# Where the norms of a decoder layer's MLP are applied, summed and written out, on eight Trainium2 cores

**Profile.** The page is one execution under the profiler, slowest core; times in us unless marked ns, Lnnn a source line. Parts: engine busy times, 40 slices in busy tenths (PEclk is TensorE's granted clock), DMA queues, the critical chain, the costliest instruction groups (busy, mean ns, idle before and its releaser), DMA issues. The chain is left out here.

```text
span 1000.3 us, 15512 instructions; the slowest of 8 cores (990.0 to 1000.3 us)
## 1 busy us (share of the span) xinstructions
PE 884.0 (88%) x6301; PEld 820.0 (82%) x6301; DVE 426.6 (43%) x711; ACT 371.2 (37%) x625; POOL 189.7 (19%) x234
## 2 busy tenths in 40 slices
PE   4999999999999999972649998967788799999994
PEld 4999789889999999971638997854467599999994
DVE  5443133252101021232548884655653556663322
ACT  5563121031213123230137763444453455543320
POOL 3872000000000000000335660020302032210013
PEclk9899999999999999985758999977788899999997
DMA  7533535566324254245899604638316244555421
GB/s 213 177 91 110 135 72 144 141 134 175 103 76 145 76 138 154 83 135 155 199 276 282 166 1 89 224 118 288 146 66 190 85 168 169 179 200 171 169 85 44
DMA packets 87943, 144.34 MB, mean 144 GB/s; under 512 B 33398, under 2 KB 73440, under 8 KB 79168
## 3 DMA queue, kind: packets, MB, share of 16 engines
q1 hardware_dynamic: 77216, 121.81, 41.8%
q0 software_dynamic: 1296, 14.16, 4.0%
q10 hardware_dynamic: 9360, 7.38, 2.7%
HBM read 114.09 MB, written 35.50 MB: 150 GB/s over the span
## 5 line engine op out<-in xcount | busy, mean ns | idle before, releaser
L588 PE MATMUL pj_PP<-pj_WH,pj_XH 128*128 128x384 f32 (+2 forms) x568 | 178.2, 314 | 12.5 <-DVE pj_XL L482 12.5
L590 PE MATMUL pj_PP<-pj_WH,pj_XL 128*128 128x384 f32 (+2 forms) x568 | 178.1, 314 | 0.0
L589 PE MATMUL pj_PP<-pj_WL,pj_XH 128*128 128x384 f32 (+2 forms) x568 | 176.8, 311 | 0.0
L475 DVE SCALAR_TENSOR_TENSOR pj_WL<-pj_WR,pj_g_pre,pj_WH 128x384 fp32r<-128x384 f32 (+2 forms) x88 | 44.9, 577 | 181.4 <-ACT pj_WH L381 175.7
L588 PEld LDWEIGHTS pj_PP<-pj_WH,pj_XH 128*128 128x128 f32 x568 | 108.6, 191 | 13.1 <-DVE pj_WL L475 7.0
L560 PE MATMUL pj_PP<-pj_XH,pj_WH 128*128 128x512 f32 (+2 forms) x320 | 108.4, 339 | 7.1 <-DVE pj_WL L475 7.1
L589 PEld LDWEIGHTS pj_PP<-pj_WL,pj_XH 128*128 128x128 f32 x568 | 108.5, 191 | 0.0
L590 PEld LDWEIGHTS pj_PP<-pj_WH,pj_XL 128*128 128x128 f32 x568 | 108.3, 191 | 0.0
L562 PE MATMUL pj_PP<-pj_XH,pj_WL 128*128 128x512 f32 (+2 forms) x320 | 107.9, 337 | 0.0
L561 PE MATMUL pj_PP<-pj_XL,pj_WH 128*128 128x512 f32 (+2 forms) x320 | 107.7, 337 | 0.0
L2384 DVE TENSOR_TENSOR ml_WL<-ml_WR,ml_WH 128x2048 fp32r<-128x2048 f32 x35 | 80.0, 2287 | 63.4 <-ACT ml_WH L2328 63.4
(11 more groups left out here) (391 smaller groups left out, 1708.6 us busy)
## 6 DMA issues: line engine op xcount, KB each, us to landing
ml_WR<-in_w_up SPq DMA_DIRECT2D x16, 1024.0 KB, 4.7
ml_WR<-in_w_down SPq DMA_DIRECT2D x16, 1024.0 KB, 4.8
pj_XR<-in_x_turned ACTq DMA_DIRECT2D x7, 1024.0 KB, 8.0
pc_K<-scratch_kX SPq DMA_DIRECT2D x12, 512.0 KB, 15.7
pb_K<-scratch_kX SPq DMA_DIRECT2D x12, 512.0 KB, 9.2
scratch_kX<-pj_KH SPq DMA_DIRECT2D x18, 256.0 KB, 3.4
scratch_kX<-pj_KL SPq DMA_DIRECT2D x18, 256.0 KB, 3.9
ml_WR<-in_w_out SPq DMA_DIRECT2D x4, 1024.0 KB, 8.1
```

The source lines that it names most:

```text
L475: dve.scalar_tensor_tensor(out=part(WL, s, k, 0, n), in0=part(WR, s, k, 0, n), scalar=g_pre[:, k:k + 1], in1=part(WH, s, k, 0, n).bitcast( ...
L588: pe.matmul(out, XH[:, k, x], hi, start=(k == 0), stop=False)
L589: pe.matmul(out, XH[:, k, x], lo, start=False, stop=False)
L590: return pe.matmul(out, XL[:, k, x], hi, start=False, stop=(k == KD - 1))
```

**Old kernel.**

- median of 3 runs: 1009.92 us (1007.18 to 1032.12)
- the profiled execution's own time: 1002.0 us
- its span, slowest core (core 4): 1000.3 us
- spans of the eight cores: 990.0 to 1000.3 us
- PE busy: 884.0 us, 88%
- DVE busy: 426.6 us, 43%
- ACT busy: 371.2 us, 37%
- POOL busy: 189.7 us, 19%
- projection: 0 to about 454 us
- mixers: about 454 to 744 us
- MLP phase: 744.5 us to the end

**Task.**

```python
def rmsnorm(x, g):
    r = lax.rsqrt(jnp.mean(x32 * x32, axis=-1, keepdims=True) + RMS_EPS)
    return x32 * r * g

h = rmsnorm(x, g_pre_mix)
...                                   # projection of h; three mixers; merge
x = x + rmsnorm(mixed @ w_out, g_post_mix)
u = jax.nn.relu(rmsnorm(x, g_pre_mlp) @ w_up)
x = x + rmsnorm(jnp.square(u) @ w_down, g_post_mlp)
```

**Change tried.**

- In the MLP phase the second root is no longer applied to the input of `w_up`. ACT makes the high part of `X1` times gain directly, DVE the low part in the same loop that updates `X1`. PE runs the first four up units side by side, one input tile after the other (`grown_together`), and makes the second norm's totals after them. The root is applied where the units are drained: DVE now takes relu and multiplies by the root in one instruction from PSUM, in place of ACT's relu.
- ACT squares a unit for the norms straight from PSUM and copies it with the gain as scale. POOL adds the first seven squared tiles one by one into the first (`added`), and PE makes two totals for each norm in place of eight, none of them between units.
- The final norm is two wide multiplications and three wide additions on DVE, none on POOL, and three DMAs, one of them from ACT's queue.
- The gains come laid out by partition, in one DMA at the head of the MLP phase and one in the projection.
- In the projection `WH` and `WL` are one tensor each, and the last three stages are placed so that the load of kA waits for the end of qB, as that of qA does, and follows it in SP's queue.

Three places of the order, before and now.

The diff, cut:

```diff
--- before.py
+++ after.py
 WIDE = 384
+TAIL_PLACES = {"oA": (0, 512), "qA": (256, 0), "kA": (512, 256)}
...
+        def place(x, s):
+
+            if STAGES[s][0] in TAIL_PLACES:
+                return KD * TAIL_PLACES[STAGES[s][0]][x is not WH]
+            return KD * WIDE * ((s % 2) if x is WH else (1 - s % 2))
+
...
-                sp.wait_ge(mm_ok, end_of[s - 2] + 1)
-                sp.dma_start(WR[s % 2][:, 0:KD * n], A[f"w_{STAGES[s][0]}"]).then_inc(w_in[s % 2], 16)
+                first = place(WR, s)
+                sp.wait_ge(mm_ok, end_of[min(s - 2, len(STAGES) - 4)] + 1)
+                sp.dma_start(WR[:, first:first + KD * n], A[f"w_{STAGES[s][0]}"]).then_inc(w_in[s % 2] if s < len(STAGES) - 1 else last_w_in, 16)
...
-                if u in end_of and end_of.index(u) + 2 < len(STAGES):
+                if u in end_of and end_of.index(u) + 3 < len(STAGES):
                     weights(end_of.index(u) + 2)
+                if u == end_of[-4]:
+                    weights(len(STAGES) - 1)
...
-            act.dma_start(g_pre[:, :], A["g_pre_mix"].rearrange("(k p) -> p k", p=P), allow_slow_non_contiguous=True).then_inc(g_in, 16)
+            act.dma_start(g_pre[:, :], A["gains"][:, 0, :]).then_inc(g_in, 16)
...
+        q1_ok, sum_ok = m.sem("q1_ok"), m.sem("sum_ok")
+        PIECES = ((0, 4), (4, 6), (6, 8))
+        FIRST = 4
...
+            sp.dma_start(gains[:, :, :], A["gains"][:, 1:4, :]).then_inc(g_in, 16)
             for b in range(READY, B):
                 if b >= RW:
                     sp.wait_ge(mm_ok, 2 * (b - RW + 1))
                 sp.dma_start(WR[b % RW][:, :], weights_of(b)).then_inc(w_in[b % RW], 16)
                 if b == 3:
-                    for x, n in (("g_post_mix", 0), ("g_pre_mlp", 1), ("g_post_mlp", 2)):
-                        sp.dma_start(gains[:, n, :], A[x].rearrange("(k p) -> p k", p=P), allow_slow_non_contiguous=True).then_inc(g_in, 16)
                     sp.dma_start(X1[:, :, 0:OWN], A["x_turned"][SEQ // OWN - 1]).then_inc(x_in, 16)
                     sp.dma_start(X1[:, :, OWN:MINE], A["xs_turned"]).then_inc(x_in, 16)
...
+            for i in (0, 2):
+                a, e = PIECES[i]
+                sp.wait_ge(y_ok, i + 1)
+                sp.dma_start(O["yT"][a:e].rearrange("k p t -> p k t"), Z[:, a:e, :]).then_inc(y_out, 16)
+            sp.wait_ge(y_out, 16 * len(PIECES))
 
         @block.gpsimd
         def _(pool):
             pool.memset(eps[:, :], EPS)
             pool.memset(ones[:, :], 1.0).then_inc(consts, 1)
+            def added(n, k):
+
+                if 0 < k < KD - 1:
+                    if n == 1:
+                        pool.wait_ge(q1_ok, k + 1)
+                    else:
+                        pool.wait_ge(q_ok, KD * (n // 2) + k + 1)
+                    if k > 1:
+                        pool.wait_ge(sum_ok, (KD - 2) * n + k - 1)
+                    pool.tensor_tensor(SQ[:, 0, :], SQ[:, 0, :], SQ[:, k, :], ALU.add).then_inc(sum_ok, 1)
+
             for k in range(KD):
-                pool.wait_ge(z_ok, k + 1)
-                pool.tensor_tensor(SQ[:, k, :], Z[:, k, :], Z[:, k, :], ALU.mult).then_inc(q_ok, 1)
+                added(0, k)
+            for k in range(KD):
+                added(1, k)
             for f in range(KF):
                 pool.wait_ge(u_ok, f + 1)
                 pool.tensor_tensor(RT[f % 3][:, :], RT[f % 3][:, :], RT[f % 3][:, :], ALU.mult).then_inc(u2_ok, 1)
             for k in range(KD):
...
+                added(2, k)
 
...
             def out(n, k):
+                norm = 0 if n < KD else 2
                 done(act, n)
-                act.activation(Z[:, k, :], bank(n), ACT.Copy).then_inc(z_ok, 1)
+                act.activation(SQ[:, k, :], bank(n), ACT.Square).then_inc(q_ok, 1)
+                act.activation(Z[:, k, :], bank(n), ACT.Copy, scale=gains[:, norm, k:k + 1]).then_inc(z_ok, 1)
...
+            act.wait_ge(g_in, 16)
...
             root(0)
             for k in range(KD):
                 act.wait_ge(x1_ok, k + 1)
+                act.activation(IH[:, k, :], X1[:, k, :], ACT.Copy, scale=gains[:, 1, k:k + 1]).then_inc(ih_ok, 1)
                 act.activation(SQ[:, k, :], X1[:, k, :], ACT.Square).then_inc(q1_ok, 1)
             root(1)
-            for k in range(KD):
-                act.wait_ge(h_ok, k + 1)
-                act.activation(IH[:, k, :], Z[:, k, :], ACT.Copy).then_inc(ih_ok, 1)
             for f in range(KF):
                 if f % GRP == 0:
                     high(OUTS + f // GRP + AHEAD)
-                done(act, KD + f)
-                if f >= 3:
-                    act.wait_ge(ul_ok, f - 2)
-                act.activation(RT[f % 3][:, :], bank(KD + f), ACT.Relu).then_inc(u_ok, 1)
-                if f:
-                    hidden(f - 1)
-            hidden(KF - 1)
+                hidden(f)
             for k in range(KD):
                 for h in range(2):
                     high(OUTS + UPS + 2 * k + h + AHEAD)
                 out(KD + KF + k, k)
             root(2)
+            a, e = PIECES[1]
+            act.wait_ge(y_ok, 2)
+            act.dma_start(O["yT"][a:e].rearrange("k p t -> p k t"), Z[:, a:e, :]).then_inc(y_out, 16)
 
...
-            def normed(n, k, x):
-
-                return dve.scalar_tensor_tensor(out=Z[:, k, :], in0=x[:, k, :], scalar=gains[:, n, k:k + 1], in1=RS[:, :], op0=ALU.mult, op1=ALU.mult)
+            def normed(a, e):
+
+                return dve.tensor_tensor(Z[:, a:e, :], Z[:, a:e, :], RS[:, None, :].broadcast_to([P, e - a, MINE]), ALU.mult)
...
-            dve.wait_ge(q_ok, KD)
-            for k in range(KD + 1):
+            dve.wait_ge(z_ok, KD)
+            for k in range(KD + 2):
                 if k < KD:
-                    normed(0, k, Z).then_inc(n_ok, 1)
-                if k:
+                    normed(k, k + 1).then_inc(n_ok, 1)
+                if 0 < k <= KD:
                     dve.wait_ge(n_ok, k)
                     dve.tensor_tensor(X1[:, k - 1, :], X1[:, k - 1, :], Z[:, k - 1, :], ALU.add).then_inc(x1_ok, 1)
+                if k > 1:
+                    dve.wait_ge(ih_ok, PARTS + k - 1)
+                    dve.scalar_tensor_tensor(out=IL[:, k - 2, :], in0=X1[:, k - 2, :], scalar=gains[:, 1, k - 2:k - 1],
+                                             in1=IH[:, k - 2, :].bitcast(F32), op0=ALU.mult, op1=ALU.subtract).then_inc(il_ok, 1)
+
+            def hidden_low(f):
+                dve.wait_ge(uh_ok, f + 1)
+                dve.tensor_tensor(UL[:, f, :], RT[f % 3][:, :], UH[:, f, :].bitcast(F32), ALU.subtract).then_inc(ul_ok, 1)
+
             dve.wait_ge(rs_ok, 2)
-            dve.wait_ge(x1_ok, KD)
-            for k in range(KD + 1):
-                if k < KD:
-                    normed(1, k, X1).then_inc(h_ok, 1)
-                if k:
-                    dve.wait_ge(ih_ok, PARTS + k)
-                    dve.tensor_tensor(IL[:, k - 1, :], Z[:, k - 1, :], IH[:, k - 1, :].bitcast(F32), ALU.subtract).then_inc(il_ok, 1)
             for f in range(KF):
                 if f % GRP == 0:
                     low(OUTS + f // GRP + AHEAD)
-                dve.wait_ge(uh_ok, f + 1)
-                dve.tensor_tensor(UL[:, f, :], RT[f % 3][:, :], UH[:, f, :].bitcast(F32), ALU.subtract).then_inc(ul_ok, 1)
+                done(dve, KD + f)
+                if f >= 3:
+                    dve.wait_ge(ul_ok, f - 2)
+                dve.scalar_tensor_tensor(out=RT[f % 3][:, :], in0=bank(KD + f), scalar=0.0, in1=RS[:, :], op0=ALU.max, op1=ALU.mult).then_inc(u_ok, 1)
+                if f:
+                    hidden_low(f - 1)
+            hidden_low(KF - 1)
             for b in range(OUTS + UPS + AHEAD, B):
                 low(b)
             dve.wait_ge(rs_ok, 3)
-            dve.wait_ge(q_ok, 2 * KD)
...
+            dve.wait_ge(z_ok, 2 * KD)
+            for a, e in ((0, 4), (4, KD)):
+                normed(a, e).then_inc(n_ok, 1)
+            for a, e in PIECES:
+                dve.wait_ge(n_ok, KD + 1 + (a > 0))
+                dve.tensor_tensor(Z[:, a:e, :], Z[:, a:e, :], X1[:, a:e, :], ALU.add).then_inc(y_ok, 1)
 
...
-                    elif n == KD:
-                        pe.wait_ge(il_ok, PARTS + k + 1)
...
+            def grown_together():
+
+                w = BLK // KD
+                for b in range(OUTS, OUTS + FIRST // GRP):
+                    pe.wait_ge(wl_ok, b)
+                for k in range(KD):
+                    pe.wait_ge(il_ok, PARTS + k + 1)
+                    for n in range(KD, KD + FIRST):
+                        b, a = n // GRP, n % GRP * P
+                        if k == 0:
+                            left(pe, n - RING)
+                        cols = slice(k * w + a, k * w + a + P)
+                        ins = product(bank(n), WH[b % RW][:, cols], WL[b % RW][:, cols], IH[:, k, :], IL[:, k, :], k == 0, k == KD - 1)
+                        if k == KD - 1:
+                            ins.then_inc(mm_ok, 1)
+
```

(18 more changed lines are left out.)

58 lines of the change are left out of this document (14 added, 44 removed).

**Forecast.** PE was taken to bound the up-projection (busy 92.06 of 92.10 us), with gains only at the seams where it waits. The terms summed to -14.6 us: 1009.9 to 995 us, range 986 to 1009.

**Effect.** Change in run time: -1.0%.

Time after: 995.14 us median (990.85 to 1066.44, 20 runs), beside 1005.57 us (1000.36 to 1032.12, 20 runs) for the kernel before. The ratio is **0.990, with a 95% interval of 0.9882 to 0.9918**: 10.1 us less, where the sum had 14.6. The upper end of both ranges comes from executions in which the cores of a die ran at a lower clock for a time; the ratio leaves these out. The profiled execution took 994.43 us.

The account below looks back on a forecast made before the run.

Parts of the forecast that it names:

- kA, -2.5: End of the projection: kA's load, now following qA's, no longer stalls PE; -2.5 us, bounds -2.6 and +2.5.
- The early gains' layout: Projection: the new layout of the gains costs nothing, being covered by loads of activations and weights.
- Output projection, -10.6: Output projection: PE runs units without waiting for POOL's square or totals between them; last product at about 771.0, -10.6 us.
- the early part is worth half: Rival, early part: late `w_up` blocks hold the first root (-3), qA's load is delayed; 1001 us, chance 0.17.
- Roots, -0.7 each: First and last root: POOL's square of the last tile drops out before the root, -0.7 us each.
- Second norm, -9.3: First root to fourth up unit: four units side by side, 15.7 us instead of 25.0, so -9.3 us.
- The ring, +15.8: Up-projection: ACT, DVE and POOL wait on each other in a cycle, 6.6 us per round against PE's 5.80; +15.8 us.
- The ring at collision prices: Rival, up-projection: DVE and POOL slow each other, rounds of 7.63 us give back 16.5 more; 1012 us, chance 0.12.
- not binding: Rival, up-projection: drains run ahead, rounds stay at 5.80 us, nearly all 15.8 stay; 979 to 981 us, chance 0.08.
- Clock in the ring: Rival, up-projection: PE's idling lowers its clock, rounds take over 10 us; 1011 to 1047 us, chance 0.06.
- Down totals, -3.1: Down-projection: seven totals between units go, a unit takes 11.60 instead of 12.05 us; -3.1 us.
- Final norm, -3.5: End: five wide DVE operations, 4.9 us, then DMA issue and landing, 3.0; 7.9 instead of 11.4 us, -3.5.

Follow-up runs that it names:

- e4_kA: Changed kernel with kA's load put back where it stood before, issued one stage later; ratio to the kernel before 0.9911.
- e2_drains: Changed kernel with ACT's high parts of the second and fourth `w_up` blocks moved behind drains and squares; ratio to the kernel before 0.9831.
- e3_totals8: Changed kernel without POOL's additions, PE making eight totals per norm behind the last product; ratio to the kernel before 0.9918.

**Why the prediction came out, step by step.**

995 us was forecast and 995.14 measured, and that they meet is luck: the sum started from a median (1009.92 of three runs) that 20 runs put at 1005.57, and its -14.6 was 4.5 too large. The forecast of the profiled span, about 986, had no such help; it was 992.7. By steps:

- **kA, -2.5.** The stall is gone and worth some 3 us beside e4_kA. Against the kernel before only 1.1 us of waiting are saved in the mean, since the term was read on core 4 (2.54; mean 1.6) and qA's wait grew by 0.5. "The early gains' layout I cost at nothing" **failed** or hid another loss: the projection's start is about 1 us later and the whole projection gained only 0.9.
- **Output projection, -10.6.** This is the step that failed. That ACT's Square and POOL's additions "lie beside PE" holds where the block is early (core 3, e2_drains), not on the cores that end last. The mechanism was named as the other bound, at 3 us; the changed kernel missed the forecast by 4.8 in the mean, and its slow cores (34.6 to 36.1 us) lie 8 to 10 above the 26.2, since the additions then run one behind another (e3_totals8), PE's totals wait for them, and the clock falls. The rival "the early part is worth half" described this better than the forecast did, though its 3 us for the late blocks were too few as well.
- **Roots, -0.7 each.** At the end, core 0: from the last drain (981.36) to Exp (983.07) 1.71 us, against 2.42 before: -0.7, right.
- **Second norm, -9.3.** First to second root was to be 17.45 us (2.4 + 11.6 + 1.7 + 1.75) and is 18.1 to 20.1, 18.8 in the mean. Right in kind, 1.4 us optimistic: the first product came 0.3 later, the totals took 0.3 longer, and the rest is clock: 13.4 to 14.3 us for the four units on six cores where 13.3 were forecast, 15.1 and 15.2 on the two at 0.81. DVE's tile was to take 1.4 us beside POOL and takes 1.6 in the mean (1.09 and 2.17 in turn, core 4), more than PE's 1.45. PE shows no wait for it behind its first product, as it began at half clock.
- **The ring, +15.8.** Shown. Its round was 6.6 and even the lower bound of 6.47 was high: 6.34. The path goes through POOL's two squares and not through DVE's tile, and no operation of DVE is lengthened. That took back less (16 x 0.26 = 4.2 us). The second norm gave 1.4 of it back, and the stall with half clock at the ring's end, which the sum left out, most of the rest: 206.5 us from first root to last where the terms make 207.5. By the Trainium skill's rule ("SBUF — State Buffer", section "SBUF: two separate sides": drains with one input in PSUM do not collide) a round was 6.5; the trace agrees on the drains, 0.42 to 0.43 beside POOL's squares. The operation between them (L2418) reads two tiles in SBUF and overlaps the first square, and there no lengthening shows either (0.42, and 1.33 for two squares). *The ring at collision prices* fell, *not binding* fell.
- **Clock in the ring.** It did not fall through the short waits (0.3 us, 13 of them on core 4), but did behind 2.8 us of them at the end. The prediction named a lower clock between 795 and 890 as a sign of being wrong. Cores 0 and 1 showed one, 0.81, with rounds as on the others and from before the ring, so it was not the clock that this rival meant.
- **Down totals, -3.1.** Right: the last six drains of the down-projection follow each other by 11.60 us, before by 12.05.
- **Final norm, -3.5.** Measured -2.1. DVE's 4.9 us were right (4.83); issue and landing were taken at 3.0 from rows of 132 KB stores and are 4.4 for the larger ones.

**What to carry to other kernels.**

Before moving a drain to another engine, follow the cycle of waits once around. Such a ring costs its length each round even if all its engines are half idle, and putting one operation a step later can open it (here 11.5 us). An engine that converts weights and drains results should not have a block that may land late ahead of drains that are ready. Read a gain on the slowest cores, where loads are latest. Wide operations save little when the stores behind them then leave in one burst.
